# A new order of the five engine queues in the mixer of a hybrid decoder layer

## The diff under test

The numbers of the tables for all five engines are replaced; no instruction and no wait rule is added or removed. Semaphore counts and the PSUM bank of a product follow from the order and change with it. In ScalarE's pass A the squares (`sq`) of a block's outputs move behind evictions of the next block's q and g; in pass B the k and q swaps, copies, squares and roots change places. In PE's pass B kv 1, the centering (`ctr`) and the mean (`ms`) of the first heads move. The sample's steps, and many loads and stores of SyncE and GpSimd, move too. The core of the diff (the rest of `ONCE` for SyncE and GpSimd has the same form):

```diff
         "A": {
...
-            "sc": (18.337, 18.892, 19.386, 20.352),
-            "kv": (20.853, 21.374, 22.692, 23.02),
-            "o": (21.805, 24.227, 25.029, 25.425),
+            "sc": (18.187, 18.392, 19.486, 20.702),
+            "kv": (20.953, 21.224, 22.742, 23.02),
+            "o": (21.805, 24.677, 25.129, 25.775),
         },
         "B": {
...
-            "kv": (13.787, 14.937, 18.734, 19.245),
-            "sc": (16.741, 17.034, 18.766, 20.54),
-            "o": (19.896, 21.462, 26.591, 27.051),
-            "ctr": (22.108, 23.692, 27.353, 27.636),
-            "ms": (24.05, 25.798, 28.022, 29.673),
+            "kv": (13.887, 16.287, 18.234, 19.245),
+            "sc": (16.991, 17.034, 18.316, 20.74),
+            "o": (19.896, 22.562, 26.641, 27.601),
+            "ctr": (20.808, 24.542, 27.703, 27.736),
+            "ms": (23.05, 25.948, 28.022, 29.973),
...
     "act": {
         "A": {
-            "f": (-0.523, 0.249, 1.486, 2.973),
-            "q": (3.232, 4.255, 5.236, 5.926),
-            "g": (7.444, 9.43, 10.321, 12.481),
-            "sq": (19.38, 22.604, 24.563, 25.092),
-            "ln": (11.407, 11.439, 13.04, 14.391),
-            "ex": (12.053, 13.519, 13.599, 15.413),
-            "root": (30.077,),
+            "f": (0.327, 0.999, 1.986, 2.723),
+            "q": (2.882, 4.055, 7.236, 7.326),
+            "g": (7.494, 9.23, 10.871, 12.131),
+            "sq": (23.18, 23.654, 23.863, 25.742),
+            "ln": (11.257, 11.989, 12.99, 14.341),
+            "ex": (12.053, 13.669, 13.699, 15.563),
+            "root": (31.527,),
         },
         "B": {
-            "k": (2.057, 4.187, 4.294, 6.797),
-            "q": (8.532, 9.052, 10.332, 12.794),
-            "g": (14.799, 14.99, 15.661, 15.913),
-            "kv": (15.078, 16.529, 17.487, 17.87),
-            "copy": (18.009, 22.77, 25.628, 25.843),
-            "sq": (21.287, 23.916, 25.884, 27.351),
-            "root": (24.41, 25.02, 28.36, 30.939),
+            "k": (2.457, 3.487, 4.844, 6.847),
+            "q": (9.532, 9.902, 11.482, 12.444),
+            "g": (14.549, 14.89, 15.011, 16.013),
+            "kv": (15.528, 17.129, 17.887, 18.62),
+            "copy": (17.909, 22.82, 25.778, 26.343),
+            "sq": (21.387, 24.366, 27.234, 29.451),
+            "root": (23.86, 25.62, 30.06, 30.939),
         },
     },
     "dve": {
         "A": {
-            "v": (13.657, 14.146, 15.588, 15.827),
-            "scan": (11.859, 11.93, 15.039, 15.714),
-            "qk": (12.95, 15.309, 15.684, 16.884),
-            "sc": (18.348, 19.319, 20.078, 20.635),
-            "kv": (20.741, 21.829, 22.288, 22.688),
-            "gate": (23.307, 24.805, 27.055, 27.424),
-            "norm": (32.207, 35.561, 35.95, 37.219),
+            "v": (13.007, 14.046, 15.088, 15.927),
+            "scan": (11.559, 11.88, 14.089, 15.714),
+            "qk": (12.85, 14.209, 15.584, 17.284),
+            "sc": (18.148, 19.719, 19.778, 20.385),
+            "kv": (20.791, 21.629, 22.288, 22.588),
+            "gate": (23.057, 24.805, 25.905, 27.424),
+            "norm": (32.107, 35.711, 35.95, 35.969),
...
 ONCE = {
     "pe": {
-        ("f", 0, "s"): 4.35, ("q", 0, "s"): 7.9, ("g", 0, "s"): 11.95, ("v", 0, "s"): 15.55, ("v", 4, "s"): 68.8,
-        ("k", 4, "s"): 71.05, ("q", 4, "s"): 74.7, ("g", 4, "s"): 82.3, ("ssc", "A"): 21.3, ("sintra", "A"): 22.3,
-        ("ssc", "B"): 82.25, ("sintra", "B"): 82.45, ("sms", "A"): 58.15, ("smu", "B"): 113.8, ("sms", "B"): 118.35,
+        ("f", 0, "s"): 4.75, ("q", 0, "s"): 5.65, ("g", 0, "s"): 12.7, ("v", 0, "s"): 15.15, ("v", 4, "s"): 69.8,
+        ("k", 4, "s"): 71.9, ("q", 4, "s"): 75.1, ("g", 4, "s"): 84.45, ("ssc", "A"): 21.4, ("sintra", "A"): 24.55,
+        ("ssc", "B"): 82.2, ("sintra", "B"): 82.2, ("sms", "A"): 58.65, ("smu", "B"): 112.3, ("sms", "B"): 118.35,
     },
     "act": {
-        ("f", 0, "s"): 3.45, ("q", 0, "s"): 6.3, ("g", 0, "s"): 12.6, ("lns",): 15.25, ("exps",): 18.8, ("sqs", "A"): 57.95,
-        ("roots", "A"): 60.05, ("k", 4, "s"): 71.05, ("q", 4, "s"): 75.6, ("g", 4, "s"): 80.57, ("sqs", "B"): 115.55,
-        ("roots", "B"): 117,
+        ("f", 0, "s"): 3.45, ("q", 0, "s"): 5.15, ("g", 0, "s"): 12.35, ("lns",): 14.8, ("exps",): 16.95, ("sqs", "A"): 57.1,
+        ("roots", "A"): 59.65, ("k", 4, "s"): 71.2, ("q", 4, "s"): 76.8, ("g", 4, "s"): 83.22, ("sqs", "B"): 113.5,
+        ("roots", "B"): 117.9,
     },
...
-PAIRS = {"A": (24.05, 28.55, 33.1, 36.3, 41.45, 44.2, 49.75, 56.3), "B": (86, 88.05, 92.35, 94.2, 99.8, 102, 108.35, 110.15)}
+PAIRS = {"A": (24.65, 28.45, 33.6, 36.1, 41.2, 43.9, 49.85, 56.3), "B": (86, 88.05, 92.25, 94.4, 99.8, 102, 107.95, 110.15)}
```

More of the change, by code:

```diff
@@ L335 @@
         "A": {
-            "v": (13.657, 14.146, 15.588, 15.827),
-            "scan": (11.859, 11.93, 15.039, 15.714),
-            "qk": (12.95, 15.309, 15.684, 16.884),
-            "sc": (18.348, 19.319, 20.078, 20.635),
-            "kv": (20.741, 21.829, 22.288, 22.688),
-            "gate": (23.307, 24.805, 27.055, 27.424),
-            "norm": (32.207, 35.561, 35.95, 37.219),
+            "v": (13.007, 14.046, 15.088, 15.927),
[5 more added lines that the diff above has]
+            "norm": (32.107, 35.711, 35.95, 35.969),
         },
         "B": {
[L345 to L350, removed]
+            "v": (0.229, 1.513, 2.549, 3.881),
+            "k": (4.135, 6.051, 6.513, 9.025),
+            "q": (10.304, 11.671, 12.173, 12.508),
+            "kv": (10.051, 12.245, 13.951, 19.746),
+            "sc": (15.664, 15.758, 18.857, 19.892),
+            "norm": (25.513, 27.369, 28.985, 30.475),
         },
@@ L355 @@
     "pe": {
[3 rows of a table removed]
[3 rows of a table added]
     },
     "act": {
-        ("f", 0, "s"): 3.45, ("q", 0, "s"): 6.3, ("g", 0, "s"): 12.6, ("lns",): 15.25, ("exps",): 18.8, ("sqs", "A"): 57.95,
-        ("roots", "A"): 60.05, ("k", 4, "s"): 71.05, ("q", 4, "s"): 75.6, ("g", 4, "s"): 80.57, ("sqs", "B"): 115.55,
-        ("roots", "B"): 117,
+        ("f", 0, "s"): 3.45, ("q", 0, "s"): 5.15, ("g", 0, "s"): 12.35, ("lns",): 14.8, ("exps",): 16.95, ("sqs", "A"): 57.1,
+        ("roots", "A"): 59.65, ("k", 4, "s"): 71.2, ("q", 4, "s"): 76.8, ("g", 4, "s"): 83.22, ("sqs", "B"): 113.5,
+        ("roots", "B"): 117.9,
     },
     "dve": {
-        ("v", 0, "s"): 16.62, ("scans",): 17, ("qks",): 20.15, ("v", 4, "s"): 69.15, ("k", 4, "s"): 74.55, ("q", 4, "s"): 76.55,
-        ("ssc", "A"): 20.95, ("sintra", "A"): 23.55, ("ssc", "B"): 81.4, ("sintra", "B"): 83.8, ("norms", "A"): 60.65,
-        ("smu", "B"): 112.15, ("norms", "B"): 118.45,
[3 rows of a table added]
     },
@@ L371 @@
         ("turn", 0, 0): 27.5, ("turn", 0, 1): 30, ("turn", 1, 0): 39, ("turn", 1, 1): 41, ("turn", 2, 0): 61, ("turn", 2, 1): 62,
[L372 to L380, removed]
[6 rows of a table removed]
@@ L387 @@
[L387 to L390, removed]
[4 rows of a table removed]
-        ("ahead", 13): 133, ("ahead", 14): 134, ("ahead", 15): 135, ("first",): 136, ("nsb",): 137,
+        ("turn", 3, 0): 78, ("turn", 3, 1): 83.5, ("turn", 4, 0): 86.5, ("turn", 4, 1): 94.125, ("turn", 5, 0): 112.5,
@@ new lines @@
+        ("turn", 5, 1): 114.125, ("turn", 6, 0): 127.5, ("turn", 6, 1): 128, ("turn", 7, 0): 131.1, ("turn", 7, 1): 132.5,
+        ("turns", "A"): 30.75, ("turns", "B"): 98.875, ("out", 0, 0): 44.5, ("out", 0, 1): 46, ("out", 0, 2): 47,
+        ("out", 0, 3): 54.5, ("out", 1, 0): 63, ("out", 1, 1): 65.156, ("out", 1, 2): 70.75, ("out", 1, 3): 75.125,
+        ("out", 2, 0): 84, ("out", 2, 1): 85, ("out", 2, 2): 86, ("out", 2, 3): 86.25, ("out", 3, 0): 104, ("out", 3, 1): 108,
+        ("out", 3, 2): 109, ("out", 3, 3): 110, ("load", 0): 0, ("load", 1): 1, ("load", 2): 2, ("load", 3): 3, ("load", 4): 4,
@@ new lines @@
+        ("load", 5): 5, ("load", 6): 6, ("load", 7): 7, ("load", 8): 8, ("load", 9): 9, ("load", 10): 10, ("load", 11): 11,
+        ("load", 12): 12, ("load", 13): 13, ("load", 14): 14, ("load", 15): 15, ("load", 16): 16, ("load", 17): 17,
+        ("load", 18): 17.25, ("load", 19): 19.5, ("load", 20): 21.5, ("load", 21): 22, ("load", 22): 24, ("load", 23): 25,
[6 rows of a table added]
+        ("load", 40): 64.312, ("s0out", "A", 7): 72, ("load", 41): 69.5, ("load", 42): 73, ("load", 43): 74, ("load", 44): 74.25,
+        ("load", 45): 76, ("load", 46): 77, ("load", 47): 79, ("load", 48): 80, ("css",): 81, ("cs", 0): 83, ("nsa",): 89,
@@ L396 @@
+        ("s0in", "B", 0): 93.75, ("s0in", "B", 1): 94.5, ("ahead", 0): 91, ("ahead", 1): 92, ("ahead", 2): 92.5, ("ahead", 3): 97,
+        ("eps",): 102.938, ("ahead", 4): 98.625, ("ahead", 5): 99, ("ahead", 6): 100, ("ahead", 7): 101, ("ahead", 8): 102,
[4 rows of a table added]
+        ("ahead", 12): 132, ("ahead", 13): 133, ("ahead", 14): 134, ("ahead", 15): 135, ("first",): 136, ("nsb",): 137,
     },
@@ L400 @@
```

(4 more changed lines are left out.)

## The computation

```python
proj = (x @ w_in).astype(f32)
qa, fa, ia, ga, qb, kb, vb, gb = jnp.split(proj, cuts, axis=-1)
f = lb + (1.0 - lb) * jax.nn.sigmoid(fa)
o_a, s_a_new = gated_recurrence(heads_a(silu(qa)), heads_a(1.0 - f), heads_a(ia), heads_a(jnp.log(f)), s_a)
o_a = o_a * lax.rsqrt(jnp.mean(jnp.square(o_a), -1, keepdims=True) + NORM_EPS) * a_norm_g
o_a = o_a.reshape(Bn, L, A_WIDTH) * jax.nn.silu(ga)
qr = rope(heads_b(qb), pos)
kr = rope(heads_b(kb), pos) * (B_HEAD_DIM ** -0.5)
o_b, s_b_new = gated_recurrence(qr, kr, heads_b(vb), logd, s_b)
o_b = (o_b - mu) * lax.rsqrt(var + NORM_EPS) * b_norm_g + b_norm_b
o_b = o_b.reshape(Bn, L, B_WIDTH) * jax.nn.silu(gb)
mix = jnp.concatenate([o_a, o_b], -1) @ w_out
```

## The kernel as it stood

| what | us |
|---|---|
| median of 3 runs (lowest, highest) | 1069.57 (1068.96, 1070.49) |
| the profiled execution's own time | 1070.13 |
| its span on the slowest core | 1068.6 |
| PE busy | 967.1 (91%) |
| DVE busy | 682.2 (64%) |
| ACT busy | 345.8 (32%) |
| POOL busy | 325.3 (30%) |

### One profiled run, no edit

How to read it: one execution, slowest core, us unless ns; L and a number is a source line. 1 busy time by engine, 2 the same in 40 slices (tenths; PEclk the granted TensorE clock), 3 DMA queues, 4 the chain that set the end, 5 groups by cost and what they waited for, 6 DMA issues and landing times.

```text
span 1068.6 us, 17345 instructions; the slowest of 8 cores (1062.4 to 1068.6 us)
## 1 busy us (share of the span) xinstructions
PE 967.1 (91%) x5188; PEld 473.7 (44%) x5188; DVE 682.2 (64%) x1087; ACT 345.8 (32%) x652; POOL 325.3 (30%) x266
## 2 busy tenths in 40 slices
PE   5888878768888986899999999999999999899997
PEld 2443433335344442344445445454454464444543
DVE  0388797987766667788854344565443343787875
ACT  1557356444747563222111111111111101233322
POOL 5535553145532042032244001322013000243444
PEclk9999999999999999899999999999999999999999
DMA  9826765666533165375666101633014000233343
GB/s 288 272 65 158 197 187 155 137 177 174 135 130 93 41 196 151 85 187 159 168 186 202 48 1 32 205 117 121 1 52 132 1 1 10 55 104 100 101 112 105
DMA packets 103291, 129.31 MB, mean 121 GB/s; under 512 B 66336, under 2 KB 71840, under 8 KB 103200
## 3 DMA queue, kind: packets, MB, share of 16 engines
q1 hardware_dynamic: 67296, 119.27, 38.1%
q10 hardware_dynamic: 35904, 8.92, 4.6%
HBM read 94.87 MB, written 17.83 MB: 105 GB/s over the span
## 4 chain that ended last, share of the span: by engine, by line
PE 68%; DVE 11%; DMA 7%; issue 7%; ACT 3%; POOL 3%; DVEq 1%; SPq 0%; ACTq 0%; POOLq 0%
PE psb L1633 15%; PE psb L1646 14%; PE psb L1664 14%; PE psb L700 6%; PE psb L1685 5%; PE psb L1610 5%; PE psb L691 4%; DMA stage<-wd 2%; PE psb L1691 1%; DMA R<-wl 1%; DVE SQ L1236 1%; DMA stage<-wu 1%; DVE LF L1179 1%; DMA nsa_s<-R 1%; PE psb L775 1%
## 5 line engine op out<-in xcount | busy, mean ns | idle before, releaser
L1633 PE MATMUL psb<-hT,wgs 128*128 128x512 bf16 (+2 forms) x880 | 179.7, 347 | 2.9 <-ACT sgt L1762 2.9
L1664 PE MATMUL psb<-wds,actb 128*128 128x512 bf16 x748 | 178.8, 380 | 3.7 <-DVE actb L1879 2.0
L1646 PE MATMUL psb<-hT,wus 128*128 128x512 bf16 (+2 forms) x880 | 179.7, 347 | 0.0
L1879 DVE TENSOR_TENSOR actb<-sgt,psb 128x512 bf16<-128x512 f32 (+2 forms) x110 | 66.7, 607 | 168.9 <-PE psb L1646 156.8
L1890 DVE TENSOR_TENSOR R<-psb,R 128x512 f32<-128x512 f32 x204 | 137.6, 689 | 45.8 <-PE psb L1664 37.3
L1762 ACT ACTIVATE sgt<-psb 128x512 f32<-128x512 f32 (+2 forms) x110 | 58.5, 531 | 327.6 <-PE psb L1633 312.9
L1633 PEld LDWEIGHTS psb<-hT,wgs 128*128 128x128 bf16 x880 | 85.8, 98 | 85.3 <-issue 3.8
L1646 PEld LDWEIGHTS psb<-hT,wus 128*128 128x128 bf16 x880 | 86.1, 98 | 76.1 <-issue 0.3
L1945 POOL TENSOR_TENSOR rs<-t2a,cm 128x1 f32<-128x1 f32 x34 | 43.9, 1291 | 243.9 <-DVE t2a L1820 243.9
L1664 PEld LDWEIGHTS psb<-wds,actb 128*128 128x128 bf16 x748 | 73.0, 98 | 86.1 <-issue 5.3
L700 PE MATMUL psb<-R 128*128 128x512 bf16 x384 | 90.2, 379 | 7.3 <-DVE EB L1235 7.3
(11 more groups left out here) (179 smaller groups left out, 1298.0 us busy)
## 6 DMA issues: line engine op xcount, KB each, us to landing
stage<-wl SPq DMA_DIRECT2D x23, 512.0 KB, 5.1
stage<-wd SPq DMA_DIRECT2D x22, 512.0 KB, 5.3
stage<-wg SPq DMA_DIRECT2D x20, 512.0 KB, 4.9
stage<-wu SPq DMA_DIRECT2D x20, 512.0 KB, 5.4
xsl<-xp SPq DMA_DIRECT2D x16, 512.0 KB, 4.6
yp<-R SPq DMA_DIRECT2D x16, 512.0 KB, 3.0
stage<-xT SPq DMA_DIRECT2D x10, 512.0 KB, 5.6
R<-wl SPq DMA_DIRECT2D x9, 512.0 KB, 8.6
```

What stands on the lines that cost most here:

```text
L1633: r = e.matmul(ps[B_G][:, 0:n], lhsT=wgs[G % 2][:, k, hs(c)], rhs=hT[:, k, t0:t0 + n], start=(k == 0), stop=(k == 7))
L1646: r = e.matmul(ps[bank][:, 0:n], lhsT=wus[G % 2][:, k, hs(c)], rhs=hT[:, k, t0:t0 + n], start=(k == 0), stop=(k == 7))
L1664: r = e.matmul(ps[B_D[q]][:], lhsT=actb[(G * NB + b) % 2][:, c, hs(t - BTILES[b][0])], rhs=wds[G % 2][:, c, half(q)], start=(c == 0), stop ...
L1879: e.tensor_tensor(out=actb[(G * NB + b) % 2][:, c, 0:n], in0=sgt[m % 2][:, 0:n], in1=ps[u_bank(G, m)][:, 0:n], op=ALU.mult).then_inc(s["ac ...
```

## Measured

Run time stayed within half a per cent, down by 0.41%.

The changed kernel took 1065.41 us (median of 5 runs, 1065.15 to 1065.60) against 1069.57 us: a ratio of 0.9959, with a 95% interval of 0.9947 to 0.9971, so 4.2 us less. Timed anew later, beside other kernels, it came to 0.9953 (0.9929 to 0.9977). The profiled execution took 1065.60 us. The medians in this document also count disturbed runs, which the ratios leave out, so the ratios are the numbers to compare.

The account below looks back on a forecast made before the run. TensorE was taken to set the mixer's pace, VectorE only where pass A runs into pass B. Gains of 0.7 + 1.0 + 0.8 + 1.2 less 1.2 made 2.5 us, so 1067.0 us, range 1062.0 to 1071.5.

Parts of the forecast that it names:

- the earlier centering and mean of head 0: Pass B: these, with the state product one place later, win some 0.3 us in each of four iterations, 1.2 us.
- its rival: New places bind elsewhere: a stall like the 1.57 us one in one or two iterations, 1071.5 us; slower given 0.20.
- the late eviction: The g3 eviction behind a table load, 1.57 us wait at 184.22; its place behind the first exponentials stays, nothing taken.
- most orders of pass A stay: Pass A: inside an iteration most orders stay; what moves is ScalarE's squares, put behind the evictions of q and g.
- the wait at the sample's mean: At 176.37 us: the sample's square moves ahead, so about 1 us of the 1.09 us wait should go.
- no eviction sits behind a waiting square any more: Pass A: with squares behind the q and g evictions, none sits behind a square that waits for the output product.
- the swap of k3: Turn of the passes: it came after a waiting square, a product waited 3.65 us; 0.7 us of that taken as gain.
- VectorE's gaps: 180 to 240 us: VectorE's work is the same, its own gaps at most 5.8 us; 0.8 us taken as gain.
- v0's bank: First iteration of pass B: a product now needs this bank, which VectorE frees later; a loss of 1.2 us.
- their number as unchanged: Table loads: none removed; one loop of pass A still has four switches, one of pass B too.

## Afterwards

### Why the prediction was right, and where its steps missed

**The outcome.** The forecast was 1067.0 us, within 1062.0 to 1071.5, and faster as the likeliest side, at 0.49; 1065.4 was measured. The sign and the range held. The sum of its terms was 2.5 us, against 4.2 measured. That it came so near is in part luck, since most of its terms were not where the time came from, and the largest gains and losses of the stages were not in it.

**The main cause.** TensorE's new order of centering, mean and output products in pass B, which fits ScalarE's new order of squares and roots there, shortened iterations 6 and 7 from 93.1 to 88.7 us. With these three rows of TensorE alone put back, the two iterations took 92.8 us, and the kernel 1.0006 times the time of before (0.9984 to 1.0027) instead of 0.9953 (0.9929 to 0.9977). The largest wait tells the mechanism: ScalarE copies a head's output, and TensorE's centering needs the copy. In the kernel before, ScalarE's timeline at iteration 7 reads:

```profile
362.70 1.28 ACT L1029 ACT_TABLE_LOAD   x1 [0.73 <-PE psb L793]
364.00 0.60 ACT L1029 ACTIVATE rs<-psb 128x512 f32<-128x512 f32 x1
364.69 0.63 ACT L1031 ACTIVATE rs<-rs 128x512 f32<-128x512 f32 x1
365.23 0.58 ACT L1012 ACTIVATE ob<-psb 128x512 f32<-128x512 f32 x1
365.70 0.59 ACT L1019 ACTIVATE ob<-psb 128x512 f32<-128x512 f32 x1
```

and TensorE's, on the same core:

```profile
362.40 1.89 PE L700 MATMUL psb<-R 128*128 128x512 bf16 x8
366.44 1.10 PE L775 MATMUL psb<-ob,tabs 128*128 128x512 f32 x2 [2.14 <-ACT ob L1019]
367.37 1.89 PE L700 MATMUL psb<-R 128*128 128x512 bf16 x8
```

The copy of head 1 (365.70) stands behind the square of head 0 (365.23) and the sample's root (364.00), and the root behind a table load of 1.28 us that itself waited 0.73 us for the sample's mean; TensorE had the centering of head 1 next, and behind it a q product that then ran without a wait. After the change, ScalarE and then TensorE:

```profile
357.95 0.60 ACT L1012 ACTIVATE ob<-psb 128x512 f32<-128x512 f32 x1
358.57 1.28 ACT L1029 ACT_TABLE_LOAD   x1
359.86 0.60 ACT L1029 ACTIVATE rs<-psb 128x512 f32<-128x512 f32 x1
360.55 0.63 ACT L1031 ACTIVATE rs<-rs 128x512 f32<-128x512 f32 x1
361.08 0.58 ACT L1019 ACTIVATE ob<-psb 128x512 f32<-128x512 f32 x1
```

```profile
360.60 1.10 PE L788 MATMUL psb<-ob,tabs 128*128 128x512 f32 x2 [0.77 <-ACT rs L1029]
361.54 0.38 PE L797 MATMUL psb<-epsb,onesb 128*128 128x512 bf16 x1
361.75 1.89 PE L700 MATMUL psb<-R 128*128 128x512 bf16 x8
363.48 1.02 PE L775 MATMUL psb<-ob,tabs 128*128 128x512 f32 x2
```

The same load is there, but the square of head 0 is done before it (357.95), and in TensorE's queue the mean of head 0 and the q product of 1.89 us now stand ahead of the centering, which starts without a wait. The load still costs 0.77 us, at the mean of head 0. These waits, 2.14 us before and 0.77 us after, are the same on all six cores.

Of the 4.4 us, 3.5 are TensorE's idle time (7.6 to 4.0 us). On each of the six cores the 2.14 us became 0.77; a wait of 1.06 us for VectorE's step of a sample state and one of 0.45 us at a mean of iteration 6 went, and one of 0.83 us fell to 0.42 or less. With the three rows back, the wait of 1.06 us was gone too, but the wait at the centering was 1.65 us, and one of 1.76 us stood at the mean of head 1 in iteration 6, where the kernel before waited 0.45 us: ScalarE's new order puts that head's square behind a root, and TensorE's old order then comes for it too early. So part of what the three rows win is that they fit ScalarE's new order; neither engine's order was tried alone in the kernel before. The last us of the 4.4 wasn't taken apart.

The forecast named a move here, the earlier centering and mean of head 0, and took 0.3 us for each of four iterations, 1.2 us in all. The place was right in part; the step that failed is the size and the head. The centering that stopped waiting is that of head 1, which moved to a later place, and the gain was 4.4 us in two iterations.

**Iteration 5.** It gave 2 to 3 us back (49.4 us before, 51.3 and 52.3 in two traces of the changed kernel). The forecast had such a loss only as its rival, a new stall of the size of the late eviction's 1.57 us in one or two iterations, with 1071.5 us in all. The stall did appear, and did not outweigh the rest. Part of it comes with the new order of loads: VectorE's rotation there waited for the table of cosines and sines, 0.9 to 3.7 us on four of eight cores in each of the two traces, and not for as much as 0.2 us in the kernel before or in the changed kernel with the old order of loads. In the new order of loads two others stand ahead of this table's. With the new order of loads alone, this wait was 0.5 to 4.9 us on seven of eight cores, iteration 5 took 52.5 us, and the kernel 1.0037 times the time of before. With the new compute queues alone, iteration 5 still took 51.4 us, so the loads are not all of it; one of the six cores, at a granted clock of 0.87 there, took 55.1 us, and the others 49.6 to 52.0.

**The second part: the middle of pass A.** It fell from 82.4 us to 78.7 and 80.3 us, and to 78.9 with pass A's compute queues alone. The forecast said that most orders of pass A stay and gave this stretch nothing but the wait at the sample's mean, 1 us. That wait, 0.90 to 1.09 us on the six cores before, did go on all six. The rest was not in the sum. On the six cores a wait of 0.73 us at a v product also went, and one of 1.2 to 1.4 us for VectorE's step of a sample state fell to 0.4 or less, while new waits for GpSimd, 1.6 us and more, stand against them. With ScalarE's squares moved alone the stretch took 81.6 us. Which of the other moves makes the gain was not isolated.

**The squares and the turn.** The forecast said that no eviction sits behind a waiting square any more. That misreads the numbers: within pass A the evictions of q2, q3 and g0 still stand right behind the first square, which itself moved later; only at the turn, from the last g product of pass A to the first v product of iteration 5, do all four swaps of k go ahead of it. There the forecast took 0.7 us from the swap of k3, and 0.8 us from VectorE's gaps. The single wait behind k3 did fall by 0.7 us, from 3.65 to 2.96, on every core. But the turn as a whole stayed (67.6 us before; 67.0, 67.3 and 68.0 in three kernels with the new compute queues). The step that failed is to count one wait as a gain of the stretch. The late g3 eviction at its start, for which the forecast took nothing, took the time back: its wait grew from 1.35 to 1.57 us to 2.52 to 2.74. VectorE's gaps did not shrink: it was idle 9.9 us of the turn before and 12.0 us after, on each kernel's slowest core.

What the squares really do showed only when they were put back in the changed kernel: the turn grew to 70.7 us, with three waits grown by 3.3 us in all, and the whole gain was gone (ratio 1.0007, 0.9989 to 1.0026). Moved alone into the kernel before they gave nothing (0.9996). The new queues of pass B alone pay 71.0 us at the turn, and those of pass A alone 70.4. So the two halves must meet at the turn in one fitted order: alone they came to 1.0022 and 0.9993, together, with the old order of loads, to 0.9943.

**The costs.** The forecast took 1.2 us off for the first iteration, where a product would wait for v0's bank. The stretch did not grow: the first two iterations took 79.4 us before and 79.9, 79.3 and 78.8 us after. Waits of 0.4 to 1.1 us for VectorE's evictions of v stood at a product or two of most cores, before on two of six; but the wait for a g eviction of ScalarE there, 2.4 to 3.2 us before, was shorter on most cores, 0.6 to 2.7 us.

**Table loads.** The forecast read their number as unchanged. There are 35 after and 33 before, each 1283 ns: one more at the g evictions and one at the root of pass A. Both come at the turn, between 235 and 244 us, where TensorE's waits are for VectorE. The Trainium skill (page ScalarE: Activation LUTs, What ACT_TABLE_LOAD costs) gives the load as about 1283 ns, which the trace agrees with, and adds a drain of about 1380 ns for each switch. Here the load at 358.57 us started 0.02 us after the square before it ended (357.95 and 0.60 us long), and the activation behind it started at 359.86. So the switch cost 1.3 us, and the measurement decides.

**What stays open.** The stage sums of one profiled execution do not add up exactly to the timed differences: over the mixer the two traces of the changed kernel are 6.3 and 3.7 us shorter than that of before. With the centerings back the stages were still 2.0 us shorter, and with the squares back 2.8 us, while both kernels timed as before. The stage from which time went is shown; how much of the timed 4.2 us each stage makes is not.

### What to carry to other kernels

Put a ready product between an instruction and the operand that another engine makes behind a table load: each engine here takes its work in a fixed order, and 1.3 us of load plus its own wait stalled the busiest engine for 2.14 us, though ScalarE was busy only 32% of the time. Value a reorder by whole stages cut at the same product, in several cores, and not by the one wait that it shortens, since the time can go to the next wait. Look at small loads too: one table that came behind two other loads cost VectorE up to 4.9 us. And test parts by undoing them in the changed kernel as well as by making them alone: two halves of a schedule may each be worth nothing alone and 0.57% together.

### What the runs showed of the hardware that was not expected

A product of eight matmuls takes 1.89 us at the full granted clock. The q product behind the long wait at the turn did not always come at that clock, and the length of the wait did not decide it. In the kernel before, this wait was 3.64 or 3.65 us on all six cores of one execution; the product took 1.89 us on three of them and 2.61, 3.38 and 3.57 us on the others. After the change the wait was 2.95 or 2.96 us; the product took 1.89 us on five cores and 2.62 us on one in the first trace, and 1.89 us on three and 2.61, 2.73 and 3.30 us on three in the second. Where it took 2.62 us the granted clock was 0.83 over the 10 us around it (218 to 228 us), and 1.00 over the same stretch of the kernel before on a core with 1.89 us. This can move a stage by more than a microsecond from one core to the next, which is why the timed ratios decide here.
